# A transformer block on eight cores: masks, unit matrix and own tokens made on the chip, and a tenth weight slot

## The chip, the cores and the metric

The kernel runs on 8 cores of one Trainium2 chip, each with its own copy of the program and its own inputs; the cores exchange nothing. The metric is device time in microseconds of the slowest core. Engines: TensorE (PE in the profile; its weight load is PEld), VectorE (DVE), ScalarE (ACT), GpSimd (POOL) and SyncE (SP), which here issues every DMA.

## The reference

One hybrid block on 512 tokens of width 1024, all in float32, with a memory of 256 tokens. What bears on this change:

```python
xn = rmsnorm(h, attn_norm_w[l])
proj = xn @ w_in[l]
...
o_a = hgrn2_mix(hq, hf, hv, lb_all[l])          # gated linear attention, 4 heads
o_b = dsa_mix(..., topk)                        # sparse attention: causal scores, top 128, rotary q and k
o_c = mem_cross(mq, mem, mem_norm_w[l], w_mem_kv[l])
merged = (gates[:, :, 0] * (o_a @ w_br_hgrn[l])
          + gates[:, :, 1] * (o_b @ w_br_dsa[l])
          + gates[:, :, 2] * (o_c @ w_br_mem[l]))
h = h + merged @ w_out[l]
m = rmsnorm(h, mlp_norm_w[l])
h = h + jnp.square(jax.nn.relu(m @ w_mlp_up[l])) @ w_mlp_down[l]
return rmsnorm(h, final_norm_w)
```

Inside `dsa_mix` a score counts only where key position <= query position (a causal mask), and queries and keys are rotated by cosine and sine tables of their positions. `hgrn2_mix` has a causal inner product within a chunk of 64 tokens.

## The kernel before

**Split of the work.** Each core computes the 64 tokens of one chunk (Q = 64) through the whole block, and recomputes what it needs of the keys and values of all earlier tokens. Its x comes turned, feature on partition: `xr` is [128, 8, 512] with the own 64 tokens first and the earlier ones at the end of the 512 columns. Nearly all weights of the block go through every core once, as a stream of units of 1 MB (`UNIT` = 2048 columns of float32 on 128 partitions).

**The order.** `PE_ORDER` is written out by hand: a list of steps for TensorE, each with its weight units. `UNITS` follows from it. SyncE's program (lines 498 to 552) walks the units in that order; `load(n)` waits until what was in the unit's slot is used up and issues the DMA. A slot is one of `SLOTS` = 9 ring buffers of 8 KB a partition, or one of 13 places that come free later (`extra`, `early`) when the tile that had been there is finished. Between the loads SyncE issues small transfers at set points: `ident` (the unit matrix, `const`) before unit sm 1, the key rotary table `rk` before proj, the memory and `rq` (the queries' rotary table) before gate 0, the causal mask after a wait for the bank of ms and before hv 0, `levmask` with `uk` and `uv` before km 0, and `xo` (the own tokens of x a second time, token on partition, two halves of 512 features stacked on the two halves of the partitions) before out, after a wait for `bias_made`.

**The engines.** A fp32 product that needs its full precision in the front of the block is done as three passes of rounded parts (L659 to L661); ScalarE makes the rounded part `w_hi` (L1085, at the start L1096), VectorE the rest `w_lo` for the first unit (L1314), GpSimd for later ones (L570). x is split likewise by ScalarE (L1099) and VectorE (L1318). The other weights are used as they come, in `packed` (L678): the own 64 tokens fill half of TensorE's columns, so a unit's two halves go to the two column halves (`side`). `packed_by_halves` (L696) does br 1 and out with 256 columns at a time. L1051 is down, and L1043 its last group, with four units the last of which comes in two parts.

**What uses the masks.** `causal` holds 0 or -1e30 for the 64 tokens by 512 places: VectorE adds it to the scores (L1439), and after 16 rounds of finding eight maxima (L1443, L1444) takes the minimum with it for `bias` (L1453), for which ScalarE has copied it to the upper 64 partitions (L1191). `lmask`, seven 64x64 masks, cuts the products of the levels (L1473) to `A` by a sum (L1475), which TensorE needs at L945; ScalarE doubles it too (L1213). `rq` is used at L1373 to L1375. `ident` is the right side of every transposition (L708) and GpSimd folds it for the final sums (L615). In out, VectorE adds bank and `xo` to `h1` (L1558). `col` is a table of columns, one number per partition each, and the first transfer of all; VectorE's L1296 to L1298 compute from it before the first weights arrive.

Of the kernel before, what the change touches and what calls it, by code (L numbers as in the profile page):

```python
# [17 lines left out]
CORES = 8  # L18
# [31 lines left out]
N_COLS = V_HG + H  # L50
# [40 lines left out]
SLOTS = 9  # L91
# [120 lines left out]
def hybrid_block(nc, x, xown, mem, stream, w_uk, wuv, const, rope_k, rope_q, levmask, mask, cols, rows, final_rows, out):  # L212
# [26 lines left out]
    lmask = place("lmask", [P, (NL + 1) * Q], RK_AT)  # L239
# [9 lines left out]
    xq = place("xq", [P, KT, Q])  # L249
    XS_AT = region(16384)  # L250
# [47 lines left out]
    XO_AT = region(N * 4)  # L298
    xo = place("xo", [P, N], XO_AT)
    xsum = place("xsum", [P, T], XO_AT)  # L300
    causal = place("causal", [P, T], XO_AT)
    RELU_AT = region(4096)
    relu = place("relu", [P, 2, T], RELU_AT)
    w_hi += [place("w_hi4", [P, UNIT // 2], RELU_AT, r32)]
# [7 lines left out]
    res = place("res", [P, N], WORK_AT)  # L312
    x_rb = place("x_rb", [P, T], BIAS_AT)
# [98 lines left out]
    with ctx:  # L412
        bank = [ctx.enter_context(nc.psum_tensor(f"bank{n}", [P, N], f32)) for n in range(BANKS)]

        def sem(name):
# [11 lines left out]
        first_half_in, last_half_in, mem_in, ident_in, first_in, rows_in, rq_in, masks_in, uk_in, uv_in, xo_in, final_in = (  # L427
            sem("first_half_in"), sem("last_half_in"), sem("mem_in"), sem("ident_in"), sem("first_in"), sem("rows_in"), sem("rq_in"),
            sem("masks_in"), sem("uk_in"), sem("uv_in"), sem("xo_in"), sem("final_in"))
# [16 lines left out]
        merged_ready, h_squared, fold_made, causal_made, lmask_in, lmask_made, v_odd_made, bias_made = (  # L446
            sem("merged_ready"), sem("h_squared"), sem("fold_made"), sem("causal_made"), sem("lmask_in"), sem("lmask_made"),
            sem("v_odd_made"), sem("bias_made"))
# [39 lines left out]
        def bank_of(key):  # L488
            return bank[TURN[key][0]]
# [65 lines left out]
        def _(pool):  # L555
# [28 lines left out]

            link(pool.memset(minus_half, -0.5))
# [27 lines left out]
            pool.wait_ge(ident_in, 16)  # L613
# [7 lines left out]
        def _(pe):  # L621
# [60 lines left out]
            def packed_by_halves(step, lhs, ready=(), ahead={}):  # L682

                units, hw = UNITS_OF[step[0]], N // 2
                for right, key in enumerate(step + (side,) for side in SIDES):
                    free(key)
                    for n in range(units):
# [5 lines left out]
                        for kk in range(2):  # L693
                            for side in range(2):
                                ws = (kk * 2 + side) * N + right * hw
                                last = pe.matmul(bank_of(key)[side * Q:(side + 1) * Q, 0:hw], lhs(2 * n + kk), w[:, ws:ws + hw],  # L696
                                                 start=n == 0 and kk == 0, stop=n == units - 1 and kk == 1)
# [50 lines left out]
            for step in PE_ORDER:  # L748
# [19 lines left out]
                elif name == "rs":  # L768

                    pe.wait_ge(ident_in, 16)  # L770
# [219 lines left out]
                elif name == "out":  # L990
                    packed_by_halves(step, lambda kk: of_rows(mgT, kk), {0: ("mgT", "left"), 2: ("mgT", "right")},
                                     {(0, 1): lambda: merged_half(1), (1, 2): lambda: h1_half(0)})
# [65 lines left out]
        def _(act):  # L1058
# [42 lines left out]
            for kk in range(KT):  # L1101
# [4 lines left out]
                act.activation(sq[:, kk % 4, :], xr[:, kk, :], ACT.Square).then_inc(x_squared, 1)  # L1106
            split(4)
# [57 lines left out]
            square_mem(3)  # L1165
            copy(qn[:], ("qn",), bank_of(("qn",))[:, 0:JH * NOPE])
# [23 lines left out]
            act.wait_ge(masks_in, 16)  # L1190
            act.activation(causal[Q:P, :], causal[0:Q, :], ACT.Copy).then_inc(causal_made, 1)  # L1191
# [20 lines left out]
            act.wait_ge(lmask_in, 16)  # L1212
            act.activation(lmask[Q:P, :], lmask[0:Q, :], ACT.Copy).then_inc(lmask_made, 1)  # L1213
# [70 lines left out]
        def _(dve):  # L1284
# [13 lines left out]
            dve.tensor_tensor(lbx[:, 2 * H:3 * H], a1, lbx[:, 0:H], ALU.subtract).then_inc(lb_diff, 1)  # L1298

# [104 lines left out]
            dve.wait_ge(rq_in, 16)  # L1404
# [33 lines left out]
            dve.wait_ge(masks_in, 16)  # L1438
# [13 lines left out]
            dve.wait_ge(causal_made, 1)  # L1452
            dve.tensor_tensor(bias[:], bias[:], causal[:], ALU.min).then_inc(bias_made, 1)  # L1453
# [16 lines left out]
            dve.wait_ge(lmask_made, 1)  # L1470
# [115 lines left out]
def shape_constants(core):  # L1586

    s, t = np.arange(P)[:, None], np.arange(P)[None, :]
    const = (s == t).astype(np.float32)
    s, t = s[:Q], t[:, :Q]  # L1590
    levmask = np.concatenate([(s // (2 * m) == t // (2 * m)) & (s % (2 * m) < m) & (t % (2 * m) >= m) for m in LEVELS]
                             + [s == t], axis=1).astype(np.float32)
    own = core * Q + np.arange(Q)
    place = np.concatenate([own, own[0] - (T - Q) + np.arange(T - Q)])
    seen = (place[None, :] >= 0) & (place[None, :] <= own[:, None])
    mask = np.where(seen, 0.0, NEG).astype(np.float32)
# [11 lines left out]
    return const, levmask, mask, rope_k, table(np.concatenate([own, own]))  # L1608
# [81 lines left out]
def lay_out(inputs):  # L1690
# [11 lines left out]
              "wuv": a["dsa_w_uv"][0].transpose(1, 0, 2).reshape(LAT, DH * VD), "cols": cols, "rows": rows,  # L1702
# [3 lines left out]
    for core in range(CORES):  # L1706
        const, levmask, mask, rope_k, rope_q = shape_constants(core)
# [6 lines left out]
        packed = np.concatenate([own[:, 0:N], own[:, N:D]], axis=0)  # L1714
        maps.append(shared | {"x": turned, "xown": packed, "const": const,
                              "rope_k": rope_k, "rope_q": rope_q, "levmask": levmask, "mask": mask})
# [3 lines left out]
ARGS = ["x", "xown", "mem", "stream", "uk", "wuv", "const", "rope_k", "rope_q", "levmask", "mask", "cols", "rows",  # L1720
        "final_rows"]
# [15 lines left out]
```

## Time and profile before

| | us |
|---|---|
| median of 2 runs | 270.25 |
| the two runs | 254.19 and 286.31 |
| the profiled execution, time | 253.58 |
| its span, slowest core (core 5) | 251.4 |
| span of its quickest core (core 7) | 249.8 |
| TensorE busy | 232.1 (92%) |
| VectorE / ScalarE / GpSimd busy | 117.1 / 89.7 / 62.7 |
| DMA traffic of the core | 79.65 MB, mean 317 GB/s |

The time contains some 2 us around the span, which counts from the first instruction to the last. Busy time of TensorE is modelled from the starts of its matmuls. A share of the DMA is the mean over the core's 16 DMA engines; in the rows below "128x512" is partitions by elements, x16 a count of records, and a fp32 product that is not a transposition has two records. What stands behind `<-` in brackets is what ended the idle time in front of an instruction.

### The profile page before, as it was taken

The page shows a single profiled execution, that of the slowest core. Times are in us where ns is not written, and L with a number is a line of the kernel's source. Part 1 is how long each engine was busy: PE and PEld are TensorE (multiplying, and loading weights), DVE is VectorE, ACT ScalarE, POOL GpSimd, SP SyncE. Part 2 cuts the span into 40 slices and gives each one's busy share as a digit, 9 for nine tenths or more (in the row PEclk, how much of TensorE's full clock was granted, in tenths as well). Part 3 has the DMA queues.
Part 4 walks back from the last instruction along what each step waited for, and adds up shares of the span by engine and source line. Part 5 has one row for each costly group of instructions (what it writes and reads, how often), then busy time and mean ns, then how long its engine had stood idle before and what let it go on. Part 6 is the DMA issues. An engine that isn't in the chain of part 4 may idle for free.

```text
span 251.4 us, 3621 instructions; the slowest of 8 cores (249.8 to 251.4 us)
## 1 busy us (share of the span) xinstructions
PE 232.1 (92%) x1451; PEld 145.2 (58%) x1451; DVE 117.1 (47%) x215; ACT 89.7 (36%) x169; POOL 62.7 (25%) x50
## 2 busy tenths in 40 slices
PE   0799999999999999999989999999999999999671
PEld 0578686674465465767978654855533334566341
DVE  2579504376999999999962017613200000000012
ACT  3577338428709450387225024621100111000001
POOL 0006379515720950071909700000000000000000
PEclk9999999999999999999999999999999999999997
DMA  4999999999999999999999999999999999999931
GB/s 130 306 324 340 336 324 328 345 326 355 335 335 335 344 338 325 340 299 304 323 335 351 335 349 318 328 355 330 352 344 338 347 336 347 335 349 339 326 126 42
DMA packets 13284, 79.65 MB, mean 317 GB/s; under 512 B 1874, under 2 KB 2194, under 8 KB 4692
## 3 DMA queue, kind: packets, MB, share of 16 engines
q1 hardware_dynamic: 13268, 79.43, 93.6%
q8 instruction: 11, 0.18, 0.4%
q14 instruction: 5, 0.04, 0.1%
HBM read 79.16 MB, written 0.26 MB: 316 GB/s over the span
## 4 chain that ended last, share of the span: by engine, by line
PE 49%; issue 42%; POOL 3%; DMA 2%; ACT 1%; SPq 0%; DVE 0%; POOLq 0%; ACTq 0%
PE bank L678 13%; PE bank L659 10%; PE bank L660 10%; PE bank L661 10%; POOL w_lo L570 3%; PE bank L708 2%; DMA xr<-in_x 2%; PE bank L931 1%; PE bank L830 1%; PE bank L850 1%; PE bank L920 1%; PE bank L745 1%; ACT w_hi L1085 0%; DVE x_lo L1318 0%; ACT x_hi L1099 0%
## 5 line engine op out<-in xcount | busy, mean ns | idle before, releaser
L570 POOL TENSOR_TENSOR w_lo<-slot,w_hi 128x1024 fp32r<-128x1024 f32 (+1 forms) x17 | 42.7, 2528 | 57.9 <-ACT w_hi L1085 57.8
L678 PE MATMUL bank<-slot,xq 128*64 128x512 f32 (+1 forms) x160 | 33.3, 556 | 0.0
L574 POOL TENSOR_TENSOR stat<-stat 128x2 f32<-128x2 f32 (+3 forms) x5 | 4.8, 959 | 106.8 <-DVE stat L1581 104.7
L678 PE MATMUL bank<-slot,hT 128*64 128x512 f32 x128 | 28.5, 595 | 0.0
L1574 DVE SCALAR_TENSOR_TENSOR h<-bank,stat,h 128x256 f32<-128x256 f32 x2 | 1.0, 484 | 55.9 <-PE bank L1043 55.9
L1085 ACT ACTIVATE w_hi<-slot 128x1024 fp32r<-128x1024 f32 (+1 forms) x18 | 18.3, 1045 | 14.3 <-DMA slot<-in_stream 10.3
L659 PE MATMUL bank<-w_hi,x_hi 128*128 128x512 f32 (+2 forms) x64 | 23.0, 359 | 0.0
L660 PE MATMUL bank<-w_lo,x_hi 128*128 128x512 f32 (+2 forms) x64 | 22.5, 351 | 0.0
L661 PE MATMUL bank<-w_hi,x_lo 128*128 128x512 f32 (+2 forms) x64 | 22.4, 351 | 0.0
L659 PE MATMUL bank<-x_hi,w_hi 128*128 128x512 f32 x32 | 13.9, 435 | 8.0 <-DVE x_lo L1318 8.0
L1051 PE MATMUL bank<-slot,uT 128*64 128x256 f32 x192 | 21.2, 380 | 0.0
L678 PEld LDWEIGHTS bank<-slot,xq 128*64 128x64 f32 x160 | 10.5, 136 | 16.1 <-issue 14.6
L678 PEld LDWEIGHTS bank<-slot,hT 128*64 128x64 f32 x128 | 8.8, 137 | 16.1 <-issue 15.9
L1051 PEld LDWEIGHTS bank<-slot,uT 128*64 128x64 f32 x192 | 13.6, 137 | 7.0 <-issue 0.3
L659 PEld LDWEIGHTS bank<-w_hi,x_hi 128*128 128x128 f32 x64 | 12.0, 188 | 4.0 <-issue 2.4
L660 PE MATMUL bank<-x_lo,w_hi 128*128 128x512 f32 x32 | 13.5, 423 | 0.0
L661 PE MATMUL bank<-x_hi,w_lo 128*128 128x512 f32 x32 | 13.5, 421 | 0.0
L661 PEld LDWEIGHTS bank<-w_hi,x_lo 128*128 128x128 f32 x64 | 12.0, 188 | 1.7
L660 PEld LDWEIGHTS bank<-w_lo,x_hi 128*128 128x128 f32 x64 | 12.0, 188 | 1.6
L659 PEld LDWEIGHTS bank<-x_hi,w_hi 128*128 128x128 f32 x32 | 6.7, 208 | 10.5 <-DVE x_lo L1318 8.2
L1262 ACT ACTIVATE u<-bank 128x512 f32<-128x512 f32 x4 | 2.4, 598 | 25.8 <-PE bank L678 25.8
L1443 DVE MAX8 stat<-work 128x8 f32<-128x512 f32 x16 | 11.1, 697 | 0.5
(271 smaller groups left out, 397.6 us busy)
## 6 DMA issues: line engine op xcount, KB each, us to landing
slot<-in_stream SPq DMA_DIRECT2D x66, 1024.0 KB, 17.2
xr<-in_x SPq DMA_DIRECT2D x3, 512.0 KB, 10.3
slot<-in_stream SPq DMA_DIRECT2D x3, 512.0 KB, 29.7
slot<-in_stream SPq DMA_DIRECT2D x2, 640.0 KB, 24.3
memr<-in_mem SPq DMA_DIRECT2D x1, 1024.0 KB, 25.0
slot<-in_stream SPq DMA_DIRECT2D x2, 488.0 KB, 11.9
slot<-in_stream SPq DMA_DIRECT2D x1, 976.0 KB, 19.3
slot<-in_stream SPq DMA_DIRECT2D x2, 256.0 KB, 5.0
```

Source lines behind the costliest of these rows:

```text
L570: pool.tensor_tensor(lo, whole, hi.bitcast(f32), ALU.subtract).then_inc(split_done, 1)
L574: return pool.tensor_tensor(rs, ms, minus_half[:, 0:rs.shape[-1]], ALU.pow)
L659: pe.matmul(out_ap, l_hi, r_hi, start=first, stop=False)
L660: pe.matmul(out_ap, l_hi, r_lo, start=False, stop=False)
L661: return pe.matmul(out_ap, l_lo, r_hi, start=False, stop=last)
L678: last = pe.matmul(bank_of(key)[side * Q:(side + 1) * Q, at:at + width], lhs(n * ks + kk), w[:, ws:ws + width], start=kx == 0, stop=kx == ...
L708: last = pe.transpose(bank_of(key)[0:width, n * rows_:(n + 1) * rows_], src, ident[0:rows_, 0:rows_])
L745: last = pe.matmul(bank_of(key)[:, t:t + 1], squares[:, t * P:(t + 1) * P], one, start=True, stop=True)
L830: last = pe.matmul(bank_of(key)[side * Q:(side + 1) * Q, 0:width], cqT[:, n, :], w[:, ws:ws + width], start=n == 0, stop=n == 1)
L1051: last = pe.matmul(bank_of(key)[side * Q:(side + 1) * Q, 0:hw], of_rows(uT[:, g, :], 2 * n + kk), w[:, ws:ws + hw], start=g == 0 and n == ...
L1085: act.activation(hi, whole, ACT.Copy).then_inc(hi_made, 1)
L1443: link(dve.max(m8, work[:]))
```

## The change

The inputs `xown`, `const`, `rope_q`, `levmask` and `mask` are gone, and with them their transfers, two waits of SyncE and two copies of ScalarE. In their place:

- GpSimd writes `count_up`, the numbers 0 to 511 along each partition (`iota`), as its first instruction.
- VectorE compares it with 15 new columns of `col`, before its first split: `ident`, twelve step masks, the diagonal and the six level masks of `lmask`, and `causal`, all on 128 partitions at once.
- ScalarE copies the own 64 tokens of the raw x to `x_own`, and the first 64 partitions of `rk` to both halves of `rq`.
- TensorE puts the own tokens into the banks of out before the weights' products (`own_tokens`: x_own turned by a product with `ident`); VectorE only copies the sum out.
- `xsum`, `causal`, `lmask` and `x_own` have room of their own, `SLOTS` is 10, and the scratch room for software DMA is set to 1024.

```diff
-SLOTS = 9
+SLOTS = 10
...
             for n in range(1, len(UNITS)):
-                if step == ("sm", 1, 0):
-                    sp.dma_start(ident, const).then_inc(ident_in, 16)
...
-                    sp.dma_start(rq[:], rope_q).then_inc(rq_in, 16)
-                if step == ("hv", 0, 0):
-                    full(sp, ("ms",))
-                    sp.dma_start(causal[0:Q, :], mask).then_inc(masks_in, 16)
...
-                    sp.dma_start(lmask[0:Q, :], levmask).then_inc(lmask_in, 16)
-                if at == 0 and step == ("out",):
-                    sp.wait_ge(bias_made, 1)
-                    sp.dma_start(xo[:], xown).then_inc(xo_in, 16)
...
+            pool.iota(count_up[:], [[1, T]], base=0, channel_multiplier=0, allow_small_or_imprecise_dtypes=True).then_inc(
+                counted_up, 1)
             link(pool.memset(minus_half, -0.5))
...
+            def own_tokens(key, right):
+                for kk in range(right * HP, KT, 4):
+                    for n in range(HP):
+                        side, c = kk // 4, n * P
+                        pe.matmul(bank_of(key)[side * Q:(side + 1) * Q, c:c + P], x_own[:, kk + n, :], ident, start=n == 0,
+                                  stop=False)
...
+            act.activation(x_own[:], xr[:, :, 0:Q], ACT.Copy).then_inc(x_own_made, 1)
             split(4)
...
+            act.wait_ge(rows_in, 32)
+            for side in range(2):
+                act.activation(rq[side * Q:(side + 1) * Q, :], rk[0:Q, 0, :], ACT.Copy).then_inc(rq_made, 1)
             copy(qn[:], ("qn",), bank_of(("qn",))[:, 0:JH * NOPE])
...
-            act.activation(causal[Q:P, :], causal[0:Q, :], ACT.Copy).then_inc(causal_made, 1)
...
-            act.activation(lmask[Q:P, :], lmask[0:Q, :], ACT.Copy).then_inc(lmask_made, 1)
...
+            dve.wait_ge(counted_up, 1)
+            column = lambda at: col[:, at:at + 1]
+            own_count = count_up[:, 0:Q]
+            dve.tensor_scalar(ident, count_up[:, 0:P], column(V_ROW), None, ALU.is_equal).then_inc(ident_made, 1)
+            dve.tensor_tensor(steps[:], own_count.unsqueeze(1).to_broadcast([P, 2 * NL, Q]),
+                              col[:, V_LEVELS:V_LEVELS + 2 * NL].unsqueeze(2).to_broadcast([P, 2 * NL, Q]),
+                              ALU.is_ge).then_inc(steps_made, 1)
+            dve.tensor_scalar(lmask[:, NL * Q:(NL + 1) * Q], own_count, column(V_OWN), None, ALU.is_equal).then_inc(masks_made, 1)
+            dve.tensor_scalar(causal[:, 0:Q], own_count, column(V_OWN), NEG, ALU.is_gt, ALU.mult).then_inc(masks_made, 1)
+            dve.tensor_scalar(causal[:, Q:T], count_up[:, Q:T], column(V_FROM), NEG, ALU.is_lt, ALU.mult).then_inc(masks_made, 1)
+            dve.wait_ge(steps_made, 1)
+            dve.tensor_tensor(lmask[:, 0:NL * Q].rearrange("p (n t) -> p n t", t=Q), steps[:, 0:NL, :], steps[:, NL:2 * NL, :],
+                              ALU.subtract).then_inc(masks_made, 1)
...
-                dve.wait_ge(xo_in, 16)
-                take(dve.tensor_tensor(h1[:, cs], xo[:, cs], bank_of(key)[:, 0:N // 2], ALU.add), key)
+                take(dve.tensor_copy(h1[:, cs], bank_of(key)[:, 0:N // 2]), key)
...
-    nc = bacc.Bacc("TRN2", target_bir_lowering=False, num_devices=CORES)
+    nc = bacc.Bacc("TRN2", target_bir_lowering=False, num_devices=CORES, dynamic_dma_scratch_size=1024)
```

## Rows read from the trace of the kernel before

**Rows 1.** The page, strip of 40 slices: the DMA share in tenths

```profile
DMA  4999999999999999999999999999999999999931
```

**Rows 2.** Spans and granted clock of the cores

```profile
core 2: 251.2 us, clock 0.994
...
core 5: 251.4 us, clock 0.994
...
core 7: 249.8 us, clock 0.995
```

**Rows 3.** Windows: three of core 5, then core 2; last columns clock, DMA share, GB/s

```profile
8.00:100.00 92.00, 92.00 (x453) 60.96 (x455) 66.24 (x124) 49.34 (x92) 39.49 (x33) 1.00 0.99 334
100.00:120.00 20.00, 20.00 (x129) 13.83 (x126) 19.45 (x28) 12.93 (x21) 6.03 (x3) 1.00 0.96 315
120.00:236.00 116.00, 112.08 (x809) 65.52 (x809) 27.05 (x52) 22.83 (x46) 16.28 (x9) 1.00 1.00 340
...
100.00:120.00 20.00, 20.00 (x127) 13.22 (x124) 19.42 (x29) 12.32 (x21) 5.12 (x2) 1.00 0.90 287
```

**Rows 4.** Waits of TensorE, core 5: us in total, times, longest

```profile
PE bank L1043 <- DMA slot<-in_stream: 4.1, 3, 1.8
PE bank L945 <- issue: 1.0, 1, 1.0
```

**Rows 5.** Timeline of the end, core 5, TensorE, last group of down: start us, us

```profile
235.75 1.95 PE L1043 MATMUL bank<-slot,uT 128*64 128x256 f32 x16 [1.78 <-DMA slot<-in_stream]
...
238.41 1.95 PE L1043 MATMUL bank<-slot,uT 128*64 128x256 f32 x16 [0.72 <-DMA slot<-in_stream]
...
241.93 3.67 PE L1043 MATMUL bank<-slot,uT 128*64 128x256 f32 x32 [1.57 <-DMA slot<-in_stream]
```

**Rows 6.** DMA issues: KB each, us from issue to landing

```profile
xo<-in_xown SPq DMA_DIRECT2D x1, 256.0 KB, 13.7
...
causal<-in_mask SPq DMA_DIRECT2D x1, 128.0 KB, 22.4
lmask<-in_levmask SPq DMA_DIRECT2D x1, 112.0 KB, 14.9
cst<-in_const SPq DMA_DIRECT2D x1, 64.0 KB, 16.4
rq<-in_rope_q SPq DMA_DIRECT2D x1, 48.0 KB, 24.4
...
col<-in_cols SPq DMA_DIRECT2D x1, 19.5 KB, 1.7
```

**Rows 7.** Groups by form, TensorE: count of records, busy us, mean ns

```profile
L1051 PE MATMUL bank<-slot,uT 128*64 128x256 f32 x192 | 21.2, 380 | 0.0
...
L931 PE MATMUL bank<-v,kdT 128*128 128x128 f32 x32 | 3.8, 278 | 0.0
```

**Rows 8.** Groups by form, VectorE and GpSimd: busy us, mean ns

```profile
L1465 DVE TENSOR_TENSOR qd<-qT,eb 128x256 f32<-128x256 f32 x1 | 2.6, 2626 | 0.0
...
L1460 DVE TENSOR_TENSOR levk<-lev,ko 128x1536 f32<-128x1536 f32 x1 | 1.7, 1743 | 0.0
...
L574 POOL TENSOR_TENSOR stat<-stat 128x9 f32<-128x9 f32 x1 | 1.8, 1800 | 0.3 <-DVE stat L1356 0.3
L588 POOL TENSOR_TENSOR xq<-x_hi,x_lo 128x512 f32<-128x512 f32 x1 | 1.7, 1738 | 0.0
```

**Rows 9.** Timeline of the start, core 5: start us, us

```profile
5.44 0.69 DVE L1314 TENSOR_TENSOR w_lo<-slot,w_hi 128x512 fp32r<-128x512 f32 x1 [2.30 <-ACT w_hi L1096]
...
7.17 0.75 DVE L1318 SCALAR_TENSOR_TENSOR x_lo<-xr,col,x_hi 128x512 fp32r<-128x512 f32 x1 [1.03 <-ACT x_hi L1099]
7.97 0.29 PEld L659 LDWEIGHTS bank<-x_hi,w_hi 128*128 128x128 f32 x1 [7.97 <-DVE x_lo L1318]
```

**Rows 10.** Timeline of ScalarE at 28 and 61 us, VectorE at 64 us

```profile
28.43 1.02 ACT L1085 ACTIVATE w_hi<-slot 128x976 fp32r<-128x976 f32 x1 [5.16 <-DMA slot<-in_stream]
...
61.63 1.91 ACT L1168 ACTIVATE b<-b 128x2048 f32<-128x2048 f32 x1
...
64.77 2.37 DVE L1422 TENSOR_TENSOR_SCAN bo<-stat,b 128x64 f32<-128x64 f32 x1
```

More of the change, by code:

```diff
@@ L49 @@
 V_Q, V_KV, V_HG = V_LB + 2 * H, V_LB + 2 * H + QL // P, V_LB + 2 * H + QL // P + 1
-N_COLS = V_HG + H
+V_ROW, V_OWN = V_HG + H, V_HG + H + 1
+V_FROM = V_OWN + 1
+V_LEVELS = V_FROM + 1
+N_COLS = V_LEVELS + 2 * NL
 N_PROJ = 2 * JH * (QK + NOPE)
@@ L209, in split_table, with hybrid_block @@
     return halves
-def hybrid_block(nc, x, xown, mem, stream, w_uk, wuv, const, rope_k, rope_q, levmask, mask, cols, rows, final_rows, out):
+def hybrid_block(nc, x, mem, stream, w_uk, wuv, rope_k, cols, rows, final_rows, out):
     f32, r32 = mybir.dt.float32, mybir.dt.float32r
@@ L238, in hybrid_block @@
     rk = place("rk", [P, TT, QK], RK_AT)
-    lmask = place("lmask", [P, (NL + 1) * Q], RK_AT)
     qaT = place("qaT", [P, JH, P], RK_AT)
@@ L249, in hybrid_block @@
     xq = place("xq", [P, KT, Q])
+    x_own = place("x_own", [P, KT, Q])
+    causal = place("causal", [P, T])
+    lmask = place("lmask", [P, (NL + 1) * Q])
     XS_AT = region(16384)
@@ L297, in hybrid_block @@
     uv = place("uv", [P, DH * VD], QX_AT + 4096)
[L298 to L301, printed above, removed]
+    xsum = place("xsum", [P, T])
     RELU_AT = region(4096)
     relu = place("relu", [P, 2, T], RELU_AT)
+    steps = place("steps", [P, 2 * NL, Q], RELU_AT)
     w_hi += [place("w_hi4", [P, UNIT // 2], RELU_AT, r32)]
@@ L312, in hybrid_block @@
     res = place("res", [P, N], WORK_AT)
+    count_up = place("count_up", [P, T], WORK_AT)
     x_rb = place("x_rb", [P, T], BIAS_AT)
@@ L426, in hybrid_block @@
         front_in = [sem(f"front_in{c}") for c in range(len(FRONT))]
-        first_half_in, last_half_in, mem_in, ident_in, first_in, rows_in, rq_in, masks_in, uk_in, uv_in, xo_in, final_in = (
-            sem("first_half_in"), sem("last_half_in"), sem("mem_in"), sem("ident_in"), sem("first_in"), sem("rows_in"), sem("rq_in"),
-            sem("masks_in"), sem("uk_in"), sem("uv_in"), sem("xo_in"), sem("final_in"))
+        first_half_in, last_half_in, mem_in, first_in, rows_in, uk_in, uv_in, final_in = (
+            sem("first_half_in"), sem("last_half_in"), sem("mem_in"), sem("first_in"), sem("rows_in"), sem("uk_in"), sem("uv_in"),
+            sem("final_in"))
+        counted_up, ident_made, steps_made, masks_made, x_own_made, rq_made = (
+            sem("counted_up"), sem("ident_made"), sem("steps_made"), sem("masks_made"), sem("x_own_made"), sem("rq_made"))
         dve_step, act_step, pool_step = sem("dve_step"), sem("act_step"), sem("pool_step")
@@ L612, in _ @@
             split(2)
-            pool.wait_ge(ident_in, 16)
+            pool.wait_ge(ident_made, 1)
             for n in range(2):
@@ L680, in packed, with packed_by_halves @@
                     done_with(last, step, n)
-            def packed_by_halves(step, lhs, ready=(), ahead={}):
+            def own_tokens(key, right):
[4 more added lines that the diff above has]
+                                  stop=False)
+            def packed_by_halves(step, lhs, ready=(), ahead={}, first=None):
                 units, hw = UNITS_OF[step[0]], N // 2
@@ L686, in packed_by_halves @@
                     free(key)
+                    if first:
+                        first(key, right)
                     for n in range(units):
@@ L696, in packed_by_halves @@
                                 last = pe.matmul(bank_of(key)[side * Q:(side + 1) * Q, 0:hw], lhs(2 * n + kk), w[:, ws:ws + hw],
-                                                 start=n == 0 and kk == 0, stop=n == units - 1 and kk == 1)
+                                                 start=not first and n == 0 and kk == 0, stop=n == units - 1 and kk == 1)
                         if right:
@@ L768, in _ @@
                 elif name == "rs":
-                    pe.wait_ge(ident_in, 16)
+                    pe.wait_ge(ident_made, 1)
                     pe.wait_ge(x_rstd, 1)
@@ L990, in _ @@
                 elif name == "out":
+                    pe.wait_ge(x_own_made, 1)
                     packed_by_halves(step, lambda kk: of_rows(mgT, kk), {0: ("mgT", "left"), 2: ("mgT", "right")},
-                                     {(0, 1): lambda: merged_half(1), (1, 2): lambda: h1_half(0)})
+                                     {(0, 1): lambda: merged_half(1), (1, 2): lambda: h1_half(0)}, own_tokens)
                 elif name == "up":
@@ L1402, in _ @@
             dve.tensor_tensor(msum[:], work[:, 0:M], work[:, M:2 * M], ALU.add).then_inc(m_summed, 1)
-            dve.wait_ge(rq_in, 16)
+            dve.wait_ge(rq_made, 2)
             full(dve, ("qir",))
@@ L1437, in _ @@
             link(dve.tensor_tensor(work[0:Q, :], work[0:Q, :], bias[0:Q, :], ALU.add))
[L1438 removed]
+            dve.wait_ge(masks_made, 4)
             link(dve.tensor_tensor(work[0:Q, :], work[0:Q, :], causal[0:Q, :], ALU.add))
@@ L1451, in _ @@
             link(dve.tensor_scalar(bias[:], work[:], TAKEN, NEG, ALU.not_equal, ALU.mult))
-            dve.wait_ge(causal_made, 1)
-            dve.tensor_tensor(bias[:], bias[:], causal[:], ALU.min).then_inc(bias_made, 1)
+            dve.tensor_tensor(bias[:], bias[:], causal[:], ALU.min)
             for kk in range(KT):
@@ L1586, in shape_constants @@
 def shape_constants(core):
[L1588 to L1592, printed above, removed]
+    s = np.arange(P) % Q
+    starts = [np.where(s % (2 * m) < m, s // (2 * m) * (2 * m) + m, 2 * Q) for m in LEVELS]
+    columns = [np.arange(P), s, np.full(P, T - core * Q)] + starts + [at + m for at, m in zip(starts, LEVELS)]
+    columns = np.stack(columns, axis=1).astype(np.float32)
     own = core * Q + np.arange(Q)
     place = np.concatenate([own, own[0] - (T - Q) + np.arange(T - Q)])
-    seen = (place[None, :] >= 0) & (place[None, :] <= own[:, None])
-    mask = np.where(seen, 0.0, NEG).astype(np.float32)
     def table(pos):
@@ L1607, in shape_constants @@
     rope_k = table(np.maximum(place, 0)).reshape(TT, P, QK).transpose(1, 0, 2).reshape(P, TT * QK)
-    return const, levmask, mask, rope_k, table(np.concatenate([own, own]))
+    return columns, rope_k
 def weight_units(a):
@@ L1701, in lay_out @@
     shared = {"mem": a["mem"][0].T.reshape(KT, P, M).transpose(1, 0, 2).reshape(P, KT * M), "stream": weight_units(a), "uk": uk,
-              "wuv": a["dsa_w_uv"][0].transpose(1, 0, 2).reshape(LAT, DH * VD), "cols": cols, "rows": rows,
+              "wuv": a["dsa_w_uv"][0].transpose(1, 0, 2).reshape(LAT, DH * VD), "rows": rows,
               "final_rows": a["final_norm_w"].reshape(2, N)}
@@ L1706, in lay_out @@
     for core in range(CORES):
-        const, levmask, mask, rope_k, rope_q = shape_constants(core)
+        columns, rope_k = shape_constants(core)
         own = tokens[core * Q:(core + 1) * Q]
@@ L1713, in lay_out @@
         turned = in_blocks(turned, [(k0 * T, k1 * T) for kind, k0, k1 in FRONT if kind == "x"])
-        packed = np.concatenate([own[:, 0:N], own[:, N:D]], axis=0)
-        maps.append(shared | {"x": turned, "xown": packed, "const": const,
-                              "rope_k": rope_k, "rope_q": rope_q, "levmask": levmask, "mask": mask})
-    return maps
-ARGS = ["x", "xown", "mem", "stream", "uk", "wuv", "const", "rope_k", "rope_q", "levmask", "mask", "cols", "rows",
-        "final_rows"]
+        maps.append(shared | {"x": turned, "rope_k": rope_k, "cols": np.concatenate([cols, columns], axis=1)})
+    return maps
+ARGS = ["x", "mem", "stream", "uk", "wuv", "rope_k", "cols", "rows", "final_rows"]
 def kernel(**inputs):
```

7 lines of the change are left out of this document (1 added, 6 removed).

## The prediction

> **What bounds the kernel now.** I read the page first. Its strip of DMA shares stands at nine tenths from the second slice of 40 to the thirty-eighth [rows 1], and the cores end within 1.6 us of one another, the slowest at 251.4 us [rows 2]. Next come the windows: on the slowest core the DMA share is 0.99, 0.96 and 1.00 in three stretches, at 334, 315 and 340 GB/s [rows 3]. The weight stream has hardly a hole, so the time of the last weight's landing is bytes over rate plus the few holes. Then the waits: TensorE waits for a DMA in only one place, L1043, the last down-projection group, 4.1 us in all; apart from its start it waits almost nowhere else, 1.0 us at L945 [rows 4]. So two chains run side by side: the DMA stream, which ends last, and TensorE, which would end 4 us earlier if the weights were there. The timeline of the end shows both: TensorE waits 1.78, 0.72 and 1.57 us for the units of the last group, starts the third of the four at 241.93 and runs the last two without a gap [rows 5]. Whatever takes work from the stream gains until those 4.07 us are used up; whatever adds work to TensorE uses them up too.
>
> **What goes from the stream.** Five transfers go: 256, 128, 112, 64 and 48 KB, together 608 KB; the column table (19.5 KB, 39 columns) grows by 15 columns, so 7.5 KB [rows 6]. Net 600.5 KB or 0.615 MB. At 340 GB/s that is 1.8 us. Small packets can cost more than their bytes. An upper bound: the first stretch, where most small transfers flow, runs at 334 against 340 GB/s, which over its 92 us is 1.6 us; were all of it due to the transfers removed, they would be worth 3.4 us. The lower bound is nothing beyond the bytes at the same rate, 1.8 us. I take 1.8, since the removed bytes are spread over three stretches and the rate barely moves.
>
> **One more slot.** It lets the sync queue ask for a unit one unit (1 MB, some 3.1 us of stream) earlier. It can only fill holes. On core 5 these are 0.04 of 20 us at 100:120, or 0.8 us, on core 2, 0.10 of 20 us, or 2.0 us [rows 3]; these are the two slowest cores (core 7, at 249.8, shows where one ends with fewer holes) [rows 2]. Between 0 and 0.8 us for the slowest; I take 0.4, because the units asked for there also wait for buffers of other kinds (the memory tile, the banks). The stream then ends 2.2 us earlier. The five issues that leave SP's queue, with their waits for the ms bank and for the bias, are worth nothing by themselves: outside 100:120 the share is 0.99 to 1.00 already, and the holes inside it are counted with the slot.
>
> **What TensorE gets.** `own_tokens` puts 8 fp32 products of 128x64 by 128x128 ahead of the out projection, 4 in each half, on TensorE's own chain; nothing hides them, for TensorE has no wait there. From above: L931 has products with 128 moving columns on the full array, 32 records for 16 products, 3.8 us, so 0.24 us each and 1.9 us for 8. From below: L1051 alternates two halves of the array; 192 records are 96 products of 256 columns in 21.2 us, 0.22 us each, though the records overlap: so 0.11 us for 128 columns, 0.9 us for 8 [rows 7]. The new code does two products on one half of the array and then two on the other, so only neighbours in the middle can overlap. I take 1.6 us. The Trainium skill (TensorEngine Tiling, Key Properties) says that different tiles can load weights and multiply in parallel; if that held for all of these whatever their order, the 8 would cost 0.9 us and TensorE's side would have 0.7 us more room. The copy that replaces the addition of the second x reads the same 128x256 from the bank, so VectorE's step stays as it was.
>
> **Masks at the front.** GpSimd's count of 512 columns is not in the trace. Nearest rows: its 128x512 tensor operation takes 1.74 us; the farthest is a power on 9 columns in 1.80 us, 0.2 us a column, which would be 102 us for 512 [rows 8]. I take 1.5 us, the nearer row's kind of work, plain streaming. It is GpSimd's first instruction of its own and waits for nothing, so it would be done before VectorE needs it. VectorE's new work: a two-input pass costs 1.74 us for 1536 columns, 1.13 ns a column [rows 8]. The six masks have 128 + 768 + 64 + 64 + 448 + 384 = 1856 columns, 2.1 us, with 0.05 us of start each 2.4 us (from below 1.5, if the one-input ones go faster; from above 3). They begin where VectorE is free, 3.14 us (5.44 less its idle 2.30), and end at 5.5, so the first w_lo slips by 0.1 us and ends at 6.2. TensorE starts after x_lo, which begins at 7.17 after 1.03 us of idle time [rows 9]: covered, with some 0.9 us to spare. If that cover goes, TensorE's whole chain slips by the excess.
>
> **ScalarE.** One pass over 2048 columns takes 1.91 us, so the copy of 512 columns of own tokens is about 0.5 us; it falls before a 5.16 us wait for a slot: free [rows 10]. The two copies of the rotary table (96 columns, under 0.3 us each by the same row) stand before the qn copy and the logarithm of b, which ends at 63.54; the first scan starts at 64.77 [rows 10], so 0.6 us fits in 1.2. The two copies that go (mask, level mask) are in ScalarE's part of a stretch where TensorE waits for nothing [rows 3]. I take all four at 0; if the cover of the logarithm were gone they would cost VectorE's chain up to 0.6 us, which TensorE meets at L945.
>
> **The sum.** Stream: third unit of the last group at 241.93 - 2.2 = 239.7. TensorE: 241.93 - 4.07 + 1.6 = 239.5. The two sides come out nearly level; the stream still decides, by 0.2 us. Gain 2.2 us; the tail behind it does not change. Even with a stream far quicker, TensorE's side caps the gain at 2.5 us (3.2 with 0.9 us of products, 2.2 with 1.9). Span 251.4 - 2.2 = 249.2, and the profiled execution's time 253.58 - 2.2 = 251.4 us. The runs shown are 254.19 and 286.31, median 270.25; the profiled execution stands beside the lower, and my number is for one like it. The change would be 0.9%, and about 2% is what a measurement of this kernel can tell from none.
>
> **Rivals.**
> (a) The stream's full saving does not arrive because TensorE becomes the bound in the middle. For it: the four-step chain of levels and masks on VectorE is what TensorE waits for at L945 [rows 4], and a 256-column product on VectorE there takes 2.63 us [rows 8], against 0.29 us that the per-column price gives, while GpSimd splits weights at the same time. Everything moves by some tenths against GpSimd, and one more such clash adds 2.3 us to TensorE's chain: 239.5 + 2.3 = 241.8, gain 0.1, time 253.5. The Trainium skill (SBUF, Who interferes with whom) names this an exclusive lock of the pair of ports that the two engines share; the stretched product agrees with it. Against it: nothing is added on either engine in that stretch, and a clash can as well fall away. 12%.
> (b) Holes and small packets are worth their upper bounds and the products overlap: stream earlier by 3.4 + 0.8 = 4.2, TensorE 238.8, gain 3.2, time 250.4. For it: core 2's 0.10 of holes. Against: order of the products. 17%.
> (c) The count is slow. It decides once it ends after about 4.0 us (3.14 plus the 0.9 to spare); each us beyond delays TensorE's start by one. The time rises above before once TensorE is 2.5 us late, that is with a count that ends after 6.5 us, or over 11 ns a column: between the 3.4 ns of the tensor operation and the 200 ns of the power. Ending at 9 us, it would give 253.58 + (9 - 4.0 - 2.5) = 256.1 us. Against it: nearer rows speak for streaming. 5%.
> (d) The change does nothing to the time: the stream is slowed by something all cores share, so that fewer bytes flow at a lower rate, and only the added products show: 253.6. Against: the share of 1.00 at 340 GB/s over 116 us has no slack. 6%.
>
> **How the numbers follow.** Forecast 60% (250.9 to 252.3), (a) 12, (b) 17, (c) 5, (d) 6. The range 249.9 to 254.3 takes in (a), (b), (d) and the 0.6 us between the profiled and the lower run, and leaves out (c) and a little of (b). Over 2% faster needs a gain of 5.1 us, beyond TensorE's cap unless its chain shrinks too: 3%. Over 2% slower needs a count that ends near 12 us, or several clashes: 4%. Within: 93%.
>
> **What would show it.** Right: HBM read lower by 0.6 MB; the DMA share at 100:120 at 0.99 on the slow cores; L1043's waits for DMA down from 4.1 us to about 0.3 to 1; 8 products at the head of out, 1.6 us from first to last; the first product still at 7.97 us; the end of the out DMA 2.2 us earlier. Wrong: a start after 8.5 us (the count), a wait at L945 of 2 us or more (a clash), waits at L1043 of over 2 us (the stream did not speed up), or none at all and a gain under 2 us (products dearer than 1.9 us).

## The result and the profile after

| | before | changed |
|---|---|---|
| median | 253.98 us (10 runs) | 251.73 us (11 runs) |
| ratio, 95% interval | 1 | 0.9885, 0.985 to 0.992 |
| profiled execution, time | 253.58 | 252.02 |
| spans of its cores | 249.8 to 251.4 | 247.0 to 250.1 |
| read from HBM | 79.16 MB | 78.54 MB |

The ratio leaves out runs in which one half of the chip was disturbed. The gain is 2.9 us by the ratio (0.0115 of 253.98). In a second series, on another chip, it was 0.9862 (0.9831 to 0.9893), 3.5 us. On a third chip, most of whose cores had a mean granted clock of 0.93, there was none: 1.0032; that is an experiment of its own below.

First the start, on core 7, the slowest, in order of time (start us, duration us):

```profile
0.84 0.56 POOL L578 IOTA count_up<- 128x512 f32 x1 [0.40 <-POOLq L1739]
...
2.96 0.28 DVE L1309 TENSOR_SCALAR cst<-count_up,col 128x128 f32<-128x128 f32 x1
...
3.16 0.95 DVE L1310 TENSOR_TENSOR steps<-count_up,col 128x768 f32<-128x768 f32 x1
...
4.35 0.45 DVE L1315 TENSOR_SCALAR causal<-count_up,col 128x448 f32<-128x448 f32 x1
4.72 0.55 DVE L1317 TENSOR_TENSOR lmask<-steps 128x384 f32<-128x384 f32 x1
...
6.17 0.69 DVE L1334 TENSOR_TENSOR w_lo<-slot,w_hi 128x512 fp32r<-128x512 f32 x1 [0.91 <-ACT w_hi L1102]
...
7.68 0.80 PE L654 MATMUL bank<-x_hi,w_hi 128*128 128x512 f32 x1 [7.68 <-DVE x_lo L1338]
```

The count takes 0.56 us and is over at 1.4. The masks run from 2.96 to 5.27 us, 2.3 us, and VectorE is still idle for 0.91 us before the first rest of weights. The first product starts at 7.68; before it was 7.97 [rows 9]. None of the new work in front is on the path. Over the eight cores the first product starts at 7.6 to 8.5 us before and at 7.7 to 8.5 us now.

Next TensorE's waits on the same core, longest first:

```profile
PE bank L654 <- DVE x_lo L1338: 7.7, 1, 7.7
PE bank L1049 <- DMA slot<-in_stream: 2.0, 2, 1.5
...
PE bank L713 <- POOL stat L567: 0.5, 1, 0.5
PE bank L950 <- issue: 0.3, 1, 0.3
```

L1049 is the L1043 of before, L950 its L945 [rows 4]. The wait for weights at the end has halved, from 4.1 to 2.0 us, on this, the slowest core; it is 1.4 us on core 2, at most 0.6 us on cores 0, 4 and 5, and 0 on cores 1, 3 and 6. So on six of the eight cores TensorE's chain is now the bound or within 0.6 us of the stream. A late start then shows in the end: core 3, second slowest with 249.4 us, has no wait for weights, but waited 10.1 us for `x_lo` in front, in two waits behind a late x, where core 1 (247.0 us) waited 7.7 us. These 2.4 us are the whole distance between the two. There is a new wait of 0.5 us for GpSimd, and the wait at L950 fell from 1.0 to 0.3 us.

The windows of core 7 (last columns: clock, DMA share, GB/s):

```profile
8.00:100.00 92.00, 91.49 (x449) 60.72 (x450) 68.21 (x124) 49.25 (x94) 40.23 (x33) 1.00 0.99 334
100.00:120.00 20.00, 20.00 (x126) 13.38 (x123) 18.65 (x28) 11.95 (x20) 5.50 (x3) 1.00 0.99 332
120.00:236.00 116.00, 114.65 (x839) 68.43 (x839) 27.21 (x52) 23.20 (x47) 16.47 (x9) 1.00 1.00 339
236.00:256.00 20.00, 7.13 (x60) 4.13 (x56) 2.32 (x6) 1.53 (x5) 0.56 (x1) 0.92 0.12 45
```

The last window of core 5 in the kernel before, to be held against this:

```profile
236.00:256.00 20.00, 8.01 (x68) 4.87 (x64) 2.32 (x6) 1.53 (x5) 0.56 (x1) 0.87 0.28 97
```

Rates outside 100:120 are as before to a GB/s; inside, 315 and 287 GB/s on the two slow cores of before [rows 3] have become 332 on the slowest of now. The share there is 0.99 or more on seven cores and 0.97 on core 3, which started late. Behind 236 us the DMA share over 20 us has a mean of 0.25 over the eight cores before and 0.12 now, 5.05 and 2.4 us of transfers: the stream ends 2.7 us earlier. The two halves of the own tokens, in the timeline of TensorE:

```profile
172.87 0.66 PE L682 MATMUL bank<-cst,x_own 128*64 128x128 f32 x8
173.30 1.08 PE L701 MATMUL bank<-slot,mgT 128*64 128x256 f32 x8
...
177.33 0.66 PE L682 MATMUL bank<-cst,x_own 128*64 128x128 f32 x8
177.77 1.95 PE L701 MATMUL bank<-slot,mgT 128*64 128x256 f32 x16
```

From the start of the own tokens to that of the next products it is 0.43 and 0.44 us, so the eight products (16 records) cost 0.87 us. The end, on core 7, to be held against [rows 5]:

```profile
234.92 1.90 PE L1049 MATMUL bank<-slot,uT 128*64 128x256 f32 x16
...
238.32 1.95 PE L1049 MATMUL bank<-slot,uT 128*64 128x256 f32 x16 [1.51 <-DMA slot<-in_stream]
...
240.79 3.67 PE L1049 MATMUL bank<-slot,uT 128*64 128x256 f32 x32 [0.52 <-DMA slot<-in_stream]
```

The third unit starts at 240.79 instead of 241.93: 1.1 us earlier on the slowest core of this execution, with 2.03 us of waiting left. The times of the two profiled executions differ by 1.6 us only.

### The profile page after: what moved, and what is told of

It reads as the page before. It is cut to its first block, busy times and chain, and to the rows that moved or that the text cites. A ratio compares the mean times of both kernels' runs of the same rounds, so it can differ in the third digit from the quotient of the medians.

```text
span 250.1 us, 3653 instructions; the slowest of 8 cores (247.0 to 250.1 us)
## 1 busy us (share of the span) xinstructions
PE 233.6 (93%) x1467; PEld 147.0 (59%) x1467; DVE 120.6 (48%) x221; ACT 89.5 (36%) x170; POOL 63.6 (25%) x51
## 3 DMA queue, kind: packets, MB, share of 16 engines
HBM read 78.54 MB, written 0.26 MB: 315 GB/s over the span
## 4 chain that ended last, share of the span: by engine, by line
PE 45%; issue 42%; POOL 5%; ACT 4%; DMA 2%; DVE 1%; POOLq 0%; SPq 0%; ACTq 0%
PE bank L673 11%; PE bank L654 11%; PE bank L655 10%; PE bank L656 10%; POOL w_lo L563 4%; DMA slot<-in_stream 2%; PE bank L713 2%; PE bank L936 2%; ACT w_hi L1091 1%; ACT b L1178 1%; PE bank L925 1%; POOL stat L567 1%; ACT L1178 1%; PE bank L750 0%; DVE work L1413 0%
## 5 line engine op out<-in xcount | busy, mean ns | idle before, releaser
L654 PEld LDWEIGHTS bank<-x_hi,w_hi 128*128 128x128 f32 x32 | 6.7, 209 | 10.1 <-DVE x_lo L1338 7.7
```

Source lines behind the costliest of these rows:

```text
L654: pe.matmul(out_ap, l_hi, r_hi, start=first, stop=False)
```

## The experiments

Each was timed against the kernel before on its own chip; ratios are to that kernel, with 95% intervals. The first four ran on a chip where the kernel before takes 257 us and the stream is slower (325 to 332 GB/s at 8:100 with nine slots, against 334 to 336); the changed kernel itself was not timed there. The theories: A, the gain is stream time, by bytes; B, it is the slot; C, TensorE's chain decides.

**Nine slots.** `SLOTS = 10` back to `SLOTS = 9`, all else as changed.

> The changed kernel with 9 slots in the ring instead of 10. Theory A (the stream's bytes carry the gain): 1.8 of the 2.9 us stay, time about 252.0, ratio to before 0.993. Rival B (the slot carries it by filling holes): the ratio goes back to 0.997 or more and the DMA share at 100:120 falls to 0.96 or less on the slow cores. Rival C (neither, TensorE's chain decides): nothing moves, 0.988.

Measured: 0.993 (0.9896 to 0.9963), which is A's number: without the slot 1.8 us stay. The holes are back all the same. Window of core 7:

```profile
100.00:120.00 20.00, 20.00 (x124) 13.01 (x121) 19.39 (x29) 11.45 (x19) 5.14 (x2) 1.00 0.92 286
```

**The slot alone.** The kernel before with

```diff
-SLOTS = 9
+SLOTS = 10
...
+    nc = bacc.Bacc("TRN2", target_bir_lowering=False, num_devices=CORES, dynamic_dma_scratch_size=1024)
```

> The kernel before with 10 slots (and the small scratch room that makes space for it), all five transfers still there. A: 0.4 us of gain, 0.998. B: 2 us or more of gain, 0.992 or less. C: nothing, 1.000.

Measured: 0.9976 (0.9951 to 1.0001), A's number again, and close enough to 1 that the interval touches it. The mechanism shows in the share, 0.99 to 1.01 on all eight cores at 100:120. Window of core 4:

```profile
100.00:120.00 20.00, 20.00 (x127) 13.56 (x124) 19.42 (x29) 12.88 (x21) 5.62 (x3) 1.00 0.99 334
```

So the slot fills every hole. It is worth 0.6 us alone, with an interval that takes in no gain at all; from the nine-slot kernel to the changed one it is 0.0045, 1.1 us, a difference across chips and no more than an indication.

**The bytes brought back.** Nine slots, and five transfers of the old sizes, at the old points of the order, to tiles that nobody reads:

```diff
+                if at == 0 and step in places_of:
+                    t = places_of[step]
+                    w = spares[t].shape[1]
+                    sp.dma_start(spares[t][:], spare[t][0:P * w].rearrange("(p c) -> p c", p=P)).then_inc(spare_in, 16)
```

> The changed kernel with 9 slots, and 608 KB brought in again at the points where the five transfers stood, to tiles that nobody reads (for 11 slots' worth of reasons the room is there only with 9 slots). Compared with the same kernel without them: A says 1.8 us longer (bytes at 340 GB/s); if small packets cost more than their bytes, up to 3.4 us; C says nothing.

Measured: 0.9989 (0.9954 to 1.0024), against 0.993 for the same kernel without them on the same chip: 0.0059, 1.5 us. The share of the DMA behind 236 us, in the mean of the eight cores, rises from 0.33 to 0.41: the stream ends 1.4 us later. The bytes are, within the intervals, the whole of what nine slots kept. The estimate of 1.8 us by the rate fits; the upper bound of 3.4 us for small packets doesn't, though with intervals of 0.9 us on either side it isn't strictly shut out. C, as nothing would move, is out for this chip.

**Four times the products.** Every product of `own_tokens` in a loop `for again in range(4)`, with `start=n == 0 and not again`.

> The changed kernel with every one of the 8 products of the own tokens done four times, so the own tokens are added four times over. The trace of the changed kernel has 0.43 us for 4 products, so 24 more cost TensorE 2.6 us. If TensorE's chain is by now level with the stream (C, and my cap of the gain): the time grows by 1.5 to 2.6 us and the waits for DMA at the last group go to 0 on all cores. If the stream still decides by a clear margin (A alone): under 1 us.

Measured: 0.9936 (0.990 to 0.9972), so 0.005 to 0.007 above the changed kernel's two series, 1.3 to 1.9 us of the 2.6 added: between A and C, at the low edge of what level chains foretold; all of this is a difference across chips. Core 0 ended at 250.3 us with no wait for weights at all, against 247.0 for the changed kernel's core 1, which has none either. That is 3.3 us, of which 2.6 are the products and 0.6 a later first product (8.3 against 7.7 us). Five of the eight cores, the slowest among them, still waited 0.4 to 2.7 us for weights, where level chains had said that these waits would go to 0. The chip is part of that: its stream has 6.2 us of transfers left behind 236 us (share 0.31 in the mean), against the 2.4 us of the changed kernel on its own chip, and so hides more of the added products. There is thus no single bound: on each core it is whichever chain is later.

**TensorE slower by itself.** The changed kernel was run once more on a chip where most cores had a mean granted clock of 0.93.

> The changed kernel itself, for comparison with the others on one chip. 0.9885 again, within 0.004.

Measured: 1.0032 (1.0018 to 1.0046): slower than before, by 0.8 us; what was expected missed. Windows of its slowest core:

```profile
8.00:100.00 92.00, 91.39 (x447) 60.89 (x449) 65.78 (x124) 49.30 (x94) 40.20 (x33) 1.00 1.00 334
100.00:120.00 20.00, 20.00 (x125) 13.10 (x122) 18.58 (x29) 11.55 (x19) 5.38 (x2) 1.00 0.99 337
120.00:170.00 50.00, 48.87 (x380) 35.40 (x380) 23.25 (x42) 17.47 (x36) 16.57 (x9) 1.00 1.00 333
170.00:236.00 66.00, 65.78 (x360) 29.16 (x358) 4.38 (x11) 6.28 (x12) 0.00 (x0) 0.82 1.00 340
236.00:256.00 20.00, 20.00 (x156) 12.33 (x153) 0.90 (x2) 0.51 (x2) 0.00 (x0) 0.81 0.11 41
```

The clock is full until 170 us, on all eight cores of this execution, and then falls to 0.81. The stream keeps its 333 to 340 GB/s and is done some 2 us behind 236 (share 0.11 over 20 us), as on the first chip (0.12), while TensorE works on without a gap to 257:

```profile
248.71 8.58 PE L1049 MATMUL bank<-slot,uT 128*64 128x256 f32 x64
```

64 records in one piece, with no wait. Here only TensorE counts, bytes and slot are worth nothing, and the products stand in the time. Their bill is 0.87 us at full clock; here it is 0.53 us from the start of each group of eight records to that of the next products, 1.06 us in all.

The chip itself is not the reason, its clock is: in some executions some of its cores kept a clock of 0.99 or more. Such cores ended at 250.6 us in the mean with the kernel before (248.4 to 251.9, 10 of them) and at 248.4 us with the changed one (246.8 to 249.5, 12 of them), 2.2 us earlier; the cores at 0.93 ended at 261.1 and 262.3 us (146 and 76 of them), 1.1 us later.

**The second copy of x back.** The changed kernel with `xo` by DMA before out, VectorE's addition, and neither `x_own` nor `own_tokens`:

```diff
-                take(dve.tensor_copy(h1[:, cs], bank_of(key)[:, 0:N // 2]), key)
+                dve.wait_ge(x_own_made, 16)
+                take(dve.tensor_tensor(h1[:, cs], xo[:, cs], bank_of(key)[:, 0:N // 2], ALU.add), key)
```

> The changed kernel with the own tokens as a second copy again (256 KB by DMA before out, VectorE adds it), and no product of own tokens on TensorE; all else as changed. Stream: 0.26 MB at 340 GB/s is 0.8 us more. TensorE: 0.87 us less. Theory A (both chains are level after the change): the slowest core, where the stream decides, is up to 0.8 us later, the quickest core up to 0.9 us earlier; ratio to the changed kernel between 0.999 and 1.003. If only the stream counted: 1.003. If only TensorE counted: 0.9965.

This first series fell on the chip of the lower clock: 1.0008 (0.9988 to 1.0029), 0.6 us below the changed kernel there, with intervals that overlap; the cores at 0.93 ended at 261.3 us in the mean against 262.3, near the 1.06 us that TensorE saves. The same kernel on a chip with a clock of 0.995, beside the changed one:

> The changed kernel once more, as the run beside the two others. With a granted clock of 0.995 on all cores the stream decides on the slow cores: 0.9885 within 0.004. With one of 0.93 on all cores TensorE decides: 1.003, as in the run before.

> The changed kernel with the second copy of x by DMA and no products of own tokens. At a clock of 0.995: within 0.003 of the changed kernel, its quickest cores up to 0.9 us earlier, its slowest up to 0.8 us later. At 0.93: 0.9 us earlier than the changed kernel, since only TensorE counts.

Measured: 0.9862 (0.9831 to 0.9893) for the changed kernel and 0.9921 (0.9891 to 0.9951) with the copy back, 1.5 us dearer, where I had said within 0.003. The stream decided, as in the case "only the stream counted" (0.8 us), and more. Its transfers end 0.7 us later (share behind 236 us 0.155 in the mean, against 0.12). In the mean of all executions the quickest core was only 0.2 us earlier (246.7 against 246.9 us), and the slowest 1.4 us later (250.2 against 248.9). The rest above 0.8 us is within the two intervals, and why it should be there stays open. So products on TensorE are the better choice at full clock and the worse one at 0.93.

**VectorE's cover in front.** The comparison for the step masks done twice, and five times, in a chain:

```diff
+            for _ in range(4):
+                link(dve.tensor_tensor(steps[:], own_count.unsqueeze(1).to_broadcast([P, 2 * NL, Q]),
+                                       col[:, V_LEVELS:V_LEVELS + 2 * NL].unsqueeze(2).to_broadcast([P, 2 * NL, Q]),
+                                       ALU.is_ge))
```

> The changed kernel with the comparison for the step masks done twice: 1.0 us more on VectorE in front, against 0.9 us of idle time. First product at 7.7 to 8.0 us, so nothing in the time. If it is at 8.7 instead, there was no cover.

Once more: VectorE's first w_lo started at 6.63 without idle time before it, the first product at 8.03 on the slowest core and at 7.6 to 8.2 us on all, against 7.7 to 8.5; one time of 250.62 us beside 250.7 for the changed kernel. The cover was there and held.

> The changed kernel with VectorE's comparison for the step masks done five times instead of once, in a chain: about 4 x 1.0 us more on VectorE before its first split. Cover by the trace of the changed kernel: 0.9 us of idle time before w_lo. Theory (the first product hangs on this chain once the cover is gone): first product at 7.7 + 4.0 - 0.9 = 10.8 us on all cores, and as TensorE's chain has hardly any wait left at the end, 2 to 3 us more in time. Rival (the start is made good later, because weights pile up and TensorE catches up): the first product late, the time up by under 1 us.

Four more: the first product at 10.6 to 11.1 us. TensorE's waits on its slowest core:

```profile
PE bank L654 <- DVE x_lo L1342: 10.7, 1, 10.7
...
PE bank L950 <- issue: 0.7, 1, 0.7
```

In this profile the four cores with a clock of 0.93 ended at 264.7 to 265.1 us, where the changed kernel on that chip had 261.3 to 262.9; the four with a clock of 0.993 or more ended at 249.5 to 251.5, where such cores had 246.8 to 249.5 with the changed kernel on the same chip. That is some 2.7 and 2.1 us for 3.0 us of later start. TensorE makes good little of it; the rival (under 1 us) is out, and (c) of the prediction had its mechanism right, though the count itself took 0.56 us.

**The order of the products.** The products again four times, but all those of one half of the array before those of the other; the cut is against the kernel with four times the products:

```diff
-                for again in range(4):
-                    for kk in range(right * HP, KT, 4):
+                for kk in range(right * HP, KT, 4):
+                    for again in range(4):
```

> The changed kernel with every product of the own tokens four times, in another order: first all 8 of one half of the array, then all 8 of the other, for each side of out (before: side by side in pairs, 1.97 us for 16). If TensorE overlaps only neighbours in its order, 16 products of 0.21 us each in two long runs take 3.3 us. If the half-width products are simply half as dear whatever the order: 1.8 to 2.0 us.

Timelines of TensorE, first the kernel with pairs, then the one with long runs (the latter on the chip of the lower clock: the granted clock is 0.81 from 174.3 to 178.3 us, and 1.00 in the stretch of the first):

```profile
173.68 1.97 PE L683 MATMUL bank<-cst,x_own 128*64 128x128 f32 x32
```

```profile
174.32 3.51 PE L683 MATMUL bank<-cst,x_own 128*64 128x128 f32 x29
177.53 0.49 PE L702 MATMUL bank<-slot,mgT 128*64 128x256 f32 x1
177.66 0.43 PE L683 MATMUL bank<-cst,x_own 128*64 128x128 f32 x2
177.85 0.43 PE L702 MATMUL bank<-slot,mgT 128*64 128x256 f32 x1
177.92 0.30 PE L683 MATMUL bank<-cst,x_own 128*64 128x128 f32 x1
```

16 products take 1.97 us with the half changing after every second one, and 3.9 us (174.32 to 178.22) in two runs of eight. Near the end a product of the next step, on the other half, is slipped in between: so overlap is between neighbours on different halves, a few records away, and not between long runs. 3.9 us at a clock of 0.81 are an estimated 3.2 us at full clock, near the 3.3 us that no overlap foretold. What the run does not part from this: in the long runs a product also comes back to the same columns of the bank after two products, in the pairs after four. Its spans, 268.0 to 269.9 us, are 7 us above the changed kernel's on that chip, about as much as the added products.

**Where the new wait for GpSimd comes from.** The two copies of the rotary table moved ahead of ScalarE's wait for the bank of cqT:

> The changed kernel with ScalarE's two copies of the rotary table moved ahead of its wait for the bank of cqT, where it is idle for 3 us. Theory: behind their old place hang the logarithm, the next rounded weights, GpSimd's split of them and its power for the memory's scales, which TensorE waits for at 69 us (0.5 us). So that wait goes, TensorE reaches L950 0.6 us earlier and waits there for VectorE's masked levels 0.9 us instead of 0.3: no gain behind 129 us. Rival (the copies have nothing to do with it, the power is late by chance): the 0.5 us at 69 us stay.

Measured: TensorE's waits on core 0:

```profile
PE bank L654 <- DVE x_lo L1338: 8.0, 1, 8.0
PE bank L1014 <- ACT gated L1282: 0.9, 1, 0.9
PE bank L950 <- issue: 0.7, 1, 0.7
PE bank L713 <- DVE prob L1547: 0.5, 1, 0.5
PE bank L713 <- DVE merged L1570: 0.2, 1, 0.2
```

The wait for GpSimd is gone, on all eight cores, and the one at L950 has grown from 0.3 to 0.7 or 0.8 us: the theory, to 0.2 us. The time of the one execution, 250.5 us, says nothing against the 250.7 of the changed kernel on another chip.

The traces show a second link that the theory left out. VectorE's scan and GpSimd's split in the changed kernel, core 7:

```profile
64.82 0.28 DVE L1442 TENSOR_TENSOR_SCAN bo<-stat,b 128x64 f32<-128x64 f32 x1
...
65.29 3.08 POOL L563 TENSOR_TENSOR w_lo<-slot,w_hi 128x1024 fp32r<-128x1024 f32 x1 [4.79 <-ACT w_hi L1091]
```

and in the kernel before, core 5, where that scan, at 64.77, takes 2.37 us [rows 10]:

```profile
64.63 2.36 POOL L570 TENSOR_TENSOR w_lo<-slot,w_hi 128x1024 fp32r<-128x1024 f32 x1 [4.18 <-ACT w_hi L1085]
```

Before, the split began just ahead of the scan, and the scan was stretched. The copies put it behind the scan, and now the split takes 3.08 or 3.09 us instead of 2.35 to 2.37, on all eight cores; with the copies moved it is back at 2.35 to 2.37. GpSimd's power for the scales thus starts 1.4 us later (68.33 against 66.95 us), half of it from the copies and half from the longer split, and 0.5 us of that reach TensorE.

## Why the prediction came out as it did

Forecast 251.4 us (249.9 to 254.3) for an execution like the profiled one; measured 252.02 for that and 251.73 in the median. The gain forecast was 2.2 us; it was 1.6 between the two profiled executions, 2.9 by the ratio and 3.5 in the second series. The mechanism was right and the number near, but the nearness is in part luck: two terms were too pessimistic, and one taken at nothing was not nothing. By its steps:

- **The bound.** Two chains side by side, the stream last, by 4 us: right. Bytes back cost 1.5 us, added products show in part, a TensorE at a lower clock takes the whole gain away.
- **The bytes.** 1.8 us: right. Nine slots keep 1.8 us, and HBM reads fell by 0.62 MB against 0.615 worked out.
- **The slot.** Holes at 100:120 filled, as said, but for core 3. The size was 0.4 us; alone it is 0.6, and 1.1 on top of the rest, the latter across chips. The stream ended 2.7 us earlier, not 2.2, which leaves 0.9 us beside the 1.8 of the bytes. Since the stream was to decide by 0.2 us, it is first of all this term by which the forecast fell short.
- **The products.** This step missed in size: 1.6 us forecast, 0.87 measured, which is the lower bound of 0.9 from L1051's row. The Trainium skill (TensorEngine Tiling, Key Properties) says that different tiles can load weights and multiply in parallel. For pairs this trace agrees, with 0.87 us for eight; in the two long runs hardly any of it shows. I had taken two products in a row on one half as mostly serial; the trace has no such loss at a run of two, and the order experiment has nearly the full loss at a run of eight. The cap of TensorE's side on the gain was so 3.2 us and not 2.5, which leaves room for a gain past 2.5; the stream, 2.7 us earlier in the mean, used it. The 3.5 us of the second series are above this cap of 3.2, within its interval.
- **The front.** Masks 2.4 us forecast, 2.3 measured; spare idle time 0.9 forecast, 0.91 measured; count 1.5 us forecast, 0.56 measured, where both were covered. The first product came 0.3 us earlier on the slowest core than on that of before, which is within the spread of the eight cores.
- **ScalarE's copies.** Taken at 0 because the logarithm has 1.2 us to spare before the scan. That was the wrong queue to look at: behind the copies also stand the next rounded weights, which GpSimd splits before it computes the memory's scales, and the split, now behind VectorE's scan and not ahead of it, takes 0.7 us more. TensorE waited 0.5 us for the scales. The sum was saved by luck: TensorE used to wait 1.0 us at L945 anyway, and 0.7 us came back there. The last experiment shows both halves of this.
- **The rivals.** (a) a new clash of 2.3 us on VectorE's chain: did not come; VectorE's 256-column product still took 2.63 us in the changed kernel, as before. A small one of its kind came elsewhere, the 0.7 us on GpSimd's split. (b) came in part: holes and overlap yes, packets no, and its gain of 3.2 us is nearer to the two series (2.9 and 3.5) than the 2.2 of the forecast. (c) needed a count that ends after 4.0 us; it ended at 1.4. (d) no.
- **What should have shown.** L1043's waits "0.3 to 1 us" came out as 2.03 on the slowest core and 0 to 1.4 on the others: one number for eight cores was the wrong form. By the prediction's own sign, "over 2 us (the stream did not speed up)", that core would count against it, though its stream did speed up; this wait also grows when TensorE starts early, as it did there. What was not forecast at all is that the sign depends on the clock: with the chains level, a TensorE at 0.93 is the bound everywhere, and then the change costs 0.3%.

## What to carry to other kernels

Where two chains end within a few us of one another, price a change on both, and say how much of the other's slack it uses; the gain is capped by the sum of that slack and what the change does to the second chain. Ask also what the sign would be if the other chain were the bound: bytes traded for products are a gain only as long as the stream ends last. For a copy put into an engine's queue, follow each piece of work behind it to its last consumer, and not just the nearest one; and look whether it changes which of VectorE and GpSimd starts first, as 0.7 us here hung on that.

## What was not expected of the hardware

- Products on the two halves of the array's columns overlap when the halves change after every two products (8 products of 128x64 by 128x128 in 0.87 us, 16 in 1.97), and hardly at all in runs of eight (16 in 3.9 us at a clock of 0.81, an estimated 3.2 at full clock).
- One of the chips gave all its cores a clock of 1.00 up to 170 us and 0.81 behind, in most executions. TensorE had been busy 48.9 us of the 50 before the fall, but on the other chips, whose cores had a mean of 0.99 or more, it is as busy; why this one differs stays open. The kernel before took 263.4 us at the least there, against 253 to 256 elsewhere.
- Whether GpSimd's split of 1024 columns starts just ahead of VectorE's scan of 64 or just behind it decides which of the two is stretched: 2.36 us for the split and 2.37 for the scan, or 3.08 and 0.28.
- GpSimd's count of 512 columns on 128 partitions takes 0.56 us, less than a third of its two-input operation on as many columns (1.74 us).
